# Norm products behind 1/rms, later recurrences, one block more ahead, and other buffers for z and g in a hybrid decoder step

### Which function is being tuned?

```python
def _rms(x, w):
    xf = x.astype(jnp.float32)
    out = xf * lax.rsqrt(jnp.mean(xf * xf, axis=-1, keepdims=True) + EPS) * w.astype(jnp.float32)
    return out.astype(x.dtype)

def _swiglu(x, w_up, w_down):
    gate, up = jnp.split(x @ w_up, 2, axis=-1)
    return (jax.nn.silu(gate) * up) @ w_down

def _mixer(h, ...):
    z, xbc, dt, q, k, v, g, gk_lr = _split(h @ w_in, SSD_SPLITS + GLA_SPLITS)
    ...  # causal conv of xbc, chunked SSD and gated linear attention recurrences
    y = y.reshape(bsz, l, D_SSD) * jax.nn.silu(z.astype(f32))
    ...
    o = _rms(o, g_gla).reshape(bsz, l, D_GLA) * jax.nn.silu(g.astype(f32))
    mixed = jnp.concatenate([y, o], axis=-1).astype(h.dtype)
    return mixed @ w_out, ...

def _layer(x, ...):
    x = x + 0.5 * _swiglu(_rms(x, g_ffn1), w_ffn1_in, w_ffn1_out)
    mix, new_state = _mixer(_rms(x, g_mix), ...)
    x = x + mix
    x = x + 0.5 * _swiglu(_rms(x, g_ffn2), w_ffn2_in, w_ffn2_out)
    return x, new_state
```

### What was edited?

ScalarE's products with the gain, which stood between the squares of a norm, now follow 1/rms (`rsqrt`), and the buffers for them are taken there. Ahead of the second half's recurrences stand four empty slots, not one. The second FFN of the first half does six blocks tile by tile ahead, not five. The z and g of the first half leave through buffers 0 to 3, 10 and 11, where 10 and 11 are `t1` and `t2`, and no longer through 4 and 5; the first uses of `t1` and `t2` by the recurrences wait for those stores.

```diff
+OB_ZG = (0, 1, 2, 3, 10, 11)
 OB_GATES, OB_XBC, OB_END, OB_LAST = (0, 1, 2, 3, 6, 7), (0, 1, 2, 3, 4, 5), (0, 1, 2, 3), (0, 1, 2, 3, 5, 7)
...
-HEAD = {(0, 0): 4, (0, 1): 4, (1, 0): 5, (1, 1): 4}
+HEAD = {(0, 0): 4, (0, 1): 4, (1, 0): 6, (1, 1): 4}
...
 def rec_slots(h, offset):
 
-    slots = [[]] * 7 + sample_slots() if h == 0 else [[]]
+    slots = [[]] * 7 + sample_slots() if h == 0 else [[], [], [], []]
     ps = [p for p in CHUNKS[h] if p > 0]
     start = len(slots)
...
-                i["sq"], i["pooled"] = [], {}
-                kcs, bufs = pooled(*u[1:]) if k == "NS" else pooled_end(*u[1:])
-                for kc in range(8):
-                    c["ac"] += 1
-                    i["sq"].append(c["ac"])
-                    if kc in kcs:
-                        take(i, "gb" if k == "NS" else "ob", bufs, ("gx", c["gx"] + 1 + kcs.index(kc)))
-                        c["ac"] += 1
-                        i["pooled"][kc] = i["gb" if k == "NS" else "ob"][-1] + (c["ac"],)
+                c["ac"] += 8
             elif k in ("N1", "Y1"):
                 i["rstd"], rread = rread, {}
-                i["sq"] = self.at[("NS" if k == "N1" else "YS",) + u[1:]]["sq"]
+                i["sq"] = self.at[("NS" if k == "N1" else "YS",) + u[1:]]["ac"]
                 self.bank_rel.append(("ac", c["ac"] + 1))
                 c["pe"] += 1
                 c["ac"] += 2
+                i["pooled"] = {}
+                kcs, bufs = pooled(*u[1:]) if k == "N1" else pooled_end(*u[1:])
+                for n, kc in enumerate(kcs):
+                    take(i, "gb" if k == "N1" else "ob", bufs, ("gx", c["gx"] + 1 + n))
+                    c["ac"] += 1
+                    i["pooled"][kc] = i["gb" if k == "N1" else "ob"][-1] + (c["ac"],)
                 if k == "Y1":
                     y1pe = c["pe"]
...
                     if k != "GD":
-                        take(i, "ob", OB_GATES if u[2] in ("v", 0, 1) else OB_XBC, None)
+                        take(i, "ob", OB_GATES if u[2] in ("v", 0, 1) else OB_ZG if k == "TM" and h == 0 else OB_XBC, None)
...
                 def sums(i, src, n):
                     b = bank(i["pe"])
                     for kc in range(8):
-                        at.wait_ge("ac", i["sq"][kc])
+                        at.wait_ge("ac", i["sq"] + kc + 1)
                         x = mm(b[:, 0:n], onesb, src(kc), kc == 0, kc == 7)
                     x.then_inc(sem["pe"], 1)
...
-                def squares(i, h, ti, dst, gcol):
+                def squares(i, h, ti, dst):
                     t0, n, gsl, xsl = xtile(h, ti)
                     for kc in range(8):
                         at.wait_ge("xk%d" % kc if (h, ti) == (0, 0) else "x1a" if (h, ti) == (0, 1) and kc < 4 else xsem[(h, min(ti, NTILE[h] - 1))], 16)
                         at.wait_ge("dv", i["xr"][kc])
                         act(dst(kc), xT[:, kc, gsl], AF.Square).then_inc(sem["ac"], 1)
-                        if kc in i["pooled"]:
-                            b, until, _ = i["pooled"][kc]
-                            if until:
-                                at.wait_ge(*until)
-                            at.wait_ge("pvg", 16)
-                            act(buf[b][:, 0:n], xT[:, kc, gsl], AF.Copy, scale=pv[:, gcol + kc:gcol + kc + 1]).then_inc(sem["ac"], 1)
...
+                def rsqrt(i, h, ti, gcol):
                     n = xtile(h, ti)[1]
                     at.wait_ge("pe", i["pe"] + 1)
                     for by, upto in i["rstd"].items():
@@ -1197,12 +1190,17 @@
                     act(rstd[:, 0:n], Dk[i["pe"] % 4][:, 0:n], AF.Ln, bias=epst, scale=1.0 / D).then_inc(sem["ac"], 1)
                     at.wait_ge("ac", i["ac"] + 1)
                     act(rstd[:, 0:n], rstd[:, 0:n], AF.Exp, scale=-0.5).then_inc(sem["ac"], 1)
+                    for kc, (b, until, _) in i["pooled"].items():
+                        if until:
+                            at.wait_ge(*until)
+                        at.wait_ge("pvg", 16)
+                        act(buf[b][:, 0:n], xT[:, kc, xtile(h, ti)[2]], AF.Copy, scale=pv[:, gcol + kc:gcol + kc + 1]).then_inc(sem["ac"], 1)
...
                 def ysum(p, b):
                     at.wait_ge("ac", P.dec_ready[p])
                     at.wait_ge("mty", 2 * p)
+                    if p == 0:
+                        at.wait_ge("ob10", 16 * P.kinds[(7, "g")][10])
                     tt(hs(t1), hs(Rk[1][:, 0:512]), bc(E3[:, p, 0:8].unsqueeze(2), [128, 8, 64]), ALU.mult).then_inc(sem["t1"], 1)
                     at.wait_ge("t1", 2 * p + 1)
...
                 def xd(p):
                     at.wait_ge("tz", 2 * p - 1)
                     at.wait_ge("xsb", 2 * p + 1)
+                    if p == 0:
+                        at.wait_ge("ob11", 16 * P.kinds[(7, "g")][11])
                     tt(hs(t2), hs(xs), bc(dsk.unsqueeze(2), [128, 8, 64]), ALU.mult).then_inc(sem["t2"], 1)
                     if p > 0:
...
```

More of the change, by code:

```diff
@@ L549, in __init__ @@
                 i["xfree"] = max(xread[b] for b in cols_of(h, ti))
-                i["pool"] = self.at[("NS", j, h, ti)]["pooled"].get(kc)
+                i["pool"] = self.at[("N1", j, h, ti)]["pooled"].get(kc)
                 by = "gx" if i["pool"] else "dv"
@@ L558, in __init__ @@
                 i["x"] = self.xready[(h, ti, kc)]
-                i["pool"] = self.at[("YS", h, ti)]["pooled"].get(kc)
+                i["pool"] = self.at[("Y1", h, ti)]["pooled"].get(kc)
                 by = "gx" if i["pool"] else "dv"
@@ L1179, in NS @@
                         at.wait_ge("pe", i["sqm"])
-                        squares(i, h, ti, lambda kc: sqm[:, kc, 0:n], (PV_G1, PV_GM, PV_G2)[j])
+                        squares(i, h, ti, lambda kc: sqm[:, kc, 0:n])
                     else:
                         at.wait_ge("pe", i["xfree"])
-                        squares(i, h, ti, lambda kc: X[:, kc, xsl], (PV_G1, PV_GM, PV_G2)[j])
+                        squares(i, h, ti, lambda kc: X[:, kc, xsl])
                 def YS(i, h, ti):
@@ L1188, in YS @@
                     at.wait_ge("pe", i["y1"])
-                    squares(i, h, ti, lambda kc: sqm[:, kc, 0:n], PV_GF)
-                def rsqrt(i, h, ti):
+                    squares(i, h, ti, lambda kc: sqm[:, kc, 0:n])
+                def rsqrt(i, h, ti, gcol):
                     n = xtile(h, ti)[1]
@@ L1199, in rsqrt @@
                     act(rstd[:, 0:n], rstd[:, 0:n], AF.Exp, scale=-0.5).then_inc(sem["ac"], 1)
+                    for kc, (b, until, _) in i["pooled"].items():
[3 more added lines that the diff above has]
+                        act(buf[b][:, 0:n], xT[:, kc, xtile(h, ti)[2]], AF.Copy, scale=pv[:, gcol + kc:gcol + kc + 1]).then_inc(sem["ac"], 1)
                 def N1(i, j, h, ti):
-                    rsqrt(i, h, ti)
+                    rsqrt(i, h, ti, (PV_G1, PV_GM, PV_G2)[j])
                 def Y1(i, h, ti):
-                    rsqrt(i, h, ti)
+                    rsqrt(i, h, ti, PV_GF)
                 def free(i, kind, k=0):
```

### What did one profiled run look like?

How to read it: one execution, slowest core, us unless ns; L and a number is a source line. 1 busy time by engine, 2 the same in 40 slices (tenths; PEclk the granted TensorE clock), 3 DMA queues, 4 the chain that set the end, 5 groups by cost and what they waited for, 6 DMA issues and landing times.

```text
span 1454.2 us, 25261 instructions; the slowest of 8 cores (1438.0 to 1454.2 us)
## 1 busy us (share of the span) xinstructions
PE 1357.8 (93%) x7718; PEld 722.3 (50%) x7789; DVE 856.2 (59%) x1613; ACT 539.9 (37%) x1263; POOL 379.9 (26%) x512
## 2 busy tenths in 40 slices
PE   4899999899789999999889977999999999999996
PEld 1344444344346566665445433444444555665664
DVE  1444454547468667776855655666676554554656
ACT  3201001568433233435667554333423442103025
POOL 1000010201224344443510343444444220100002
PEclk9899999999899999999999999999999999999998
DMA  8954544376598857575566862775765333635533
GB/s 185 219 83 69 78 69 60 69 164 149 145 184 224 198 110 124 109 144 99 90 149 152 178 146 55 137 145 102 153 129 98 60 68 62 119 63 88 96 72 131
DMA packets 107954, 173.62 MB, mean 119 GB/s; under 512 B 26392, under 2 KB 63280, under 8 KB 107824
## 3 DMA queue, kind: packets, MB, share of 16 engines
q0 software_dynamic: 26784, 86.16, 38.7%
q1 hardware_dynamic: 81040, 85.84, 20.0%
HBM read 219.95 MB, written 38.16 MB: 177 GB/s over the span
## 4 chain that ended last, share of the span: by engine, by line
PE 78%; DVE 5%; DMA 5%; ACT 5%; issue 4%; POOL 1%; SPq 1%; DVEq 0%; another core or an unknown queue 0%; ACTq 0%; POOLq 0%
PE pd L903 74%; PE pr L903 2%; DMA b_x<-xT 2%; ACT b_buf L1161 1%; DMA zg_t<-b_buf 1%; DVE b_xn L1419 1%; ACT L1161 1%; DVE b_buf L1419 1%; DMA b_buf<-st_ssd 1%; DVE b_x L1419 1%; ACT b_xn L1161 1%; DMA b_bca<-acum_t 1%; DMA qkb_t<-b_buf 1%; POOL b_bca L1679 0%; PE pr L1108 0%
## 5 line engine op out<-in xcount | busy, mean ns | idle before, releaser
L903 PE MATMUL pd<-b_xn,b_ring 128*128 128x384 bf16 (+3 forms) x4003 | 778.3, 351 | 39.7 <-DVE b_xn L1419 17.7
L903 PEld LDWEIGHTS pd<-b_xn,b_ring 128*128 128x128 bf16 (+1 forms) x4040 | 394.1, 99 | 396.1 <-issue 68.7
L1161 ACT ACTIVATE b_buf<-pd 128x384 f32<-128x384 f32 (+1 forms) x274 | 147.2, 540 | 522.2 <-PE pd L903 469.1
L903 PE MATMUL pd<-b_gT,b_ring 128*128 128x384 bf16 (+2 forms) x1784 | 333.8, 343 | 5.5 <-DVE b_x L1419 3.1
L1419 DVE SCALAR_TENSOR_TENSOR b_buf<-b_buf,pd 128x384 f32<-128x384 f32 (+1 forms) x220 | 133.4, 606 | 309.1 <-ACT b_buf L1161 309.1
L1689 POOL DMA_DIRECT2D b_ring<-wst x186 | 105.3, 566 | 693.3 <-PE pd L903 645.4
L903 PEld LDWEIGHTS pd<-b_gT,b_ring 128*128 128x128 bf16 x1800 | 173.0, 98 | 152.4 <-issue 8.9
L1419 DVE SCALAR_TENSOR_TENSOR b_x<-pd,b_x 128x384 f32<-128x384 f32 (+2 forms) x328 | 191.6, 596 | 79.7 <-PE pd L903 78.7
L1416 DVE TENSOR_TENSOR b_gT<-b_buf,pd 128x384 bf16<-128x384 f32 (+1 forms) x220 | 133.1, 605 | 42.2 <-PE pd L903 33.9
L903 PE MATMUL pd<-b_ring,b_xn 128*128 128x512 bf16 x394 | 94.2, 384 | 1.7 <-DVE b_x L1419 0.7
L1419 DVE SCALAR_TENSOR_TENSOR b_xn<-b_x,b_pv,b_rstd 128x384 bf16<-128x384 f32 (+1 forms) x92 | 74.2, 829 | 24.9 <-ACT b_rstd L1161 23.0
(11 more groups left out here) (154 smaller groups left out, 1047.8 us busy)
## 6 DMA issues: line engine op xcount, KB each, us to landing
b_ring<-wst POOLq DMA_DIRECT2D x120, 512.0 KB, 7.2
b_ring<-wst POOLq DMA_DIRECT2D x32, 384.0 KB, 6.4
b_ring<-wst POOLq DMA_DIRECT2D x32, 320.0 KB, 5.7
zg_t<-b_buf SPq DMA_DIRECT2D x34, 256.0 KB, 5.2
b_bca<-acum_t SPq DMA_DIRECT2D x17, 512.0 KB, 9.5
b_qkb<-qkb_t SPq DMA_DIRECT2D x17, 384.0 KB, 6.8
b_x<-xT SPq DMA_DIRECT2D x3, 1536.0 KB, 17.7
b_xc<-xc_t SPq DMA_DIRECT2D x17, 256.0 KB, 5.9
```

Of the source, the lines that this page charges most:

```text
L903: return e.matmul(out, lhsT=lhsT, rhs=rhs, start=start, stop=stop)
L1161: return e.activation(out=out, in_=in_, func=func, **kw)
```

### How fast was the old version?

| | |
|---|---|
| time, median of 3 | 1456.96 us (1455.57 to 1462.35) |
| time of the profiled execution | 1455.76 us |
| its span on the slowest core | 1454.2 us |
| TensorE busy | 1357.8 us (93%) |
| VectorE busy | 856.2 us (59%) |
| ScalarE busy | 539.9 us (37%) |
| GpSimd busy | 379.9 us (26%) |
| chain that ended last, by engine | PE 78%, DVE 5%, DMA 5%, ACT 5%, issue 4% |
| within it, of the span | DMA `zg_t<-b_buf` 1%, DMA `b_bca<-acum_t` 1%, DVE `b_xn` 1% |

### What happened to the run time?

Run time went down by 0.73%.

The changed kernel took 1447.11 us (median; the kernel before 1460.89 us beside it), a ratio of 0.9927 with a 95% interval of 0.9905 to 0.9948, so about 10.7 us (0.0073 of 1460.89) faster. The profiled execution took 1446.14 us.

What follows compares the result with a forecast made beforehand. TensorE was taken to bound the kernel, so only its gaps and the half clock after them could be won: 6 + 6 + 3 + 1 = 16 us, cut to 12 for reappearing gaps, giving 1445 us, between 1434 and 1456.

Steps and rivals of the forecast that it cites:

- What bounds the kernel, and the total: Whole kernel: TensorE bounds it, busy about 1,358 of 1,454 us, only gaps and half clock recoverable; 12 us less.
- The buffers: Opening of second half's first FFN: buffers 4 and 5 come free earlier; about 5 of 7.4 us, 1 us of clock.
- The slots: Stretch from 822 to 905 us: three more empty slots put the recurrence past xc's reload and behind the squares; 6 us.
- The sixth block: Second FFN of the first half: one more block ahead gives the next norm 3.5 us cover, worth 1 us at most.
- The norms: Norms: ScalarE's copies leave the way to 1/rms, products start sooner; TensorE waits in four or five norms, 3 us in all.
- The strongest way to slower: Norms and recurrences: copies delay ScalarE, GpSimd's products end each norm, denser slots hold TensorE's queue; 8 us, 1465 us, slower 0.08.

### Why was the prediction right in the whole, and where its terms missed?

**The main cause.** The kernel became 10.7 us faster (ratio 0.9927) because TensorE waits less in two places. While the first half's output projection and second FFN run beside the second half's recurrences it gained 6.3 us (241.8 to 235.5 us; its gaps of over 0.3 us went from 16.7 to 12.0 us), and in the stage that opens the second half's first FFN 4.3 us (278.2 to 273.9 us; gaps 13.5 to 11.1 us). In the first place three parts share the gain: four empty slots alone gave 2.7 us, the sixth block alone 2.2 us and the products behind 1/rms alone 1.6 us, all three 6.3 us; the sum is clear of the spread of the cores (238.7 to 243.5 us before, 234.6 to 237.5 us after), the shares, the 1.6 us above all, are less sure. In the second place it is the buffers: that stage took 278.2 to 279.6 us in each of five kernels with z and g in buffers 0 to 5, and 273.2 to 275.1 us in each of five with t1 and t2.

**What bounds the kernel, and the total: right.** The forecast was 12 us less, 1445 us in a range of 1434 to 1456; 1447.11 us came, 10.7 us less by the ratio. TensorE's matmuls were to stay as they were and the gaps to shrink: its busy time went from 1357.8 to 1363.6 us (with 7789 matmul records where there were 7718) while the span fell from 1454.2 to 1444.5 us. ScalarE's and GpSimd's totals were to stay, and did (539.9 and 539.6 us, 379.9 and 378.9 us). That the sum came so near is in part luck: the terms added up to 16 us, of which 4 us were taken off for gaps that reappear elsewhere, with no row for their size, and the terms for the slots and the norms were too large while the one for the sixth block was too small.

**The buffers: right in place and kind.** The forecast took 6 us, of 7.4 us of waits and of clock. The stage gave 4.3 us. One of the two waits (4.23 us, for a silu buffer that a store still held) went, and the clock from 365 to 392 us rose from 0.83 to 1.00 on one core, and from 0.94 to 0.97 in the median over the eight. The other stayed: six buffers are still a ring of six, and ScalarE stood 5.23 us on the store of t1. What makes this wait seems to be the depth of the ring against stores that took 8 to 9 us to land there; that is read from the trace, and no ring of another depth was tried. The buffers alone in the kernel before were not run either; with z and g back in buffers 0 to 5 the changed kernel's stage was 5.6 us longer.

**The slots: right about the wait, too large in the stage.** The forecast said that three more empty slots would put the recurrence behind the reload of xc (a wait of 4.84 us) and behind ScalarE's squares, and took 6 us. The reload's wait did go. But alone the slots gave 2.7 us in that stage, and when they were taken out of the changed kernel the stage grew by 1.3 us only, and the whole took as long (0.9923 against 0.9927). The whole with the slots alone was 5.3 us faster by its ratio (0.9964, with an interval of 3.2 to 7.3 us), near the 6 us, but no stage of the trace shows the other half, so the size of this term stays open within 2.7 to 5.3 us for the slots alone. The squares did move ahead, under the output projection. What the forecast overlooked is the next thing in ScalarE's queue: the recurrence's exponentials now stand between the squares and 1/rms. The timeline of ScalarE after, core 3, with TensorE's sums for this norm:

```profile
838.50 0.63 ACT L1160 ACTIVATE b_xn<-b_x 128x512 bf16<-128x512 f32 x1 [1.10 <-DVE b_x L1414]
...
840.90 1.89 PE L902 MATMUL pd<-b_xn,b_onesb 128*128 128x512 bf16 x8
...
844.93 1.28 ACT L1160 ACT_TABLE_LOAD   x1 [5.80 <-POOL b_eqk L1679]
...
846.95 0.67 ACT L1160 ACTIVATE b_rstd<-pd,b_epst 128x512 f32<-128x512 f32 x1
```

The last square ended at 839.13 us and TensorE's sums at 842.79, but 1/rms began at 846.95, since ScalarE stood 5.80 us for GpSimd's part of the recurrence. After that the products of the norm shared VectorE with the recurrence's, and the FFN opened with waits of 0.46, 2.30 and 2.24 us (core 4). A wait for a reload was traded for waits for the normed tile. That the exponentials' place costs this was read from the trace and not tried by moving them.

**The sixth block: too small by more than half.** The forecast gave it 1 us at most. Alone it shortened the stage by 2.2 us (and the kernel by 2.9 us, ratio 0.9980), and without it the changed kernel's stage was 2.6 us longer, with waits of 2.92 and 2.76 us for the second tile's norm. Before the change these waits were 0.53, 2.30 and 2.74 us, and with the sixth block alone they were gone, with one of 2.82 us for `b_xdt` of the recurrence in their place. The normed tile was late by more than the 1 us that the forecast allowed. The slots' lost size and this one's gained size hid each other in the sum.

**The norms: wrong.** The forecast took 3 us over four or five norms. With the copies put back among the squares the kernel was not slower (0.9908 against 0.9927). Alone they shortened the stage of the recurrences by 1.6 us, and without them the changed kernel's stage was 1.0 us longer, both within the spread of the cores. In the mixer's norm the squares are paced by VectorE's updates of x: ScalarE waited 0.40 to 0.45 us for one before most of them, so copies among them were free. The second step of 1/rms began 3.78 us behind the start of VectorE's last update before it, in both kernels (at 266.04 and 265.52 us on core 4). Behind 1/rms the copies held back a small exponential, and with it VectorE, whose first norm product began 7.16 us behind that update instead of 5.33 (at 268.90 and 267.59 us). This cost little: the 68 us that hold the norm were 0.2 us longer. The stage around it (first half's mixer norm and the start of its projections) was 1.7 us longer, 122.4 us instead of 120.7, but nearly all of that came some 30 us later, where cores run in steps of 1.7 us. With the small exponential put ahead the stage took 120.5 us and the kernel 0.9902, yet with the sixth block alone in the kernel before, where no norm was touched, it took 122.2 us as well. So that the copies made those 1.7 us is not shown.

**The strongest way to slower** named just this, copies between the exponential and ScalarE's next work, with two more effects, 8 us together. It is real: VectorE's first norm product began 1.8 us later against the update ahead of it. What the kernel paid for it that the runs show is 0.2 us, and the 1.7 us of the stage at most; the sign did not turn.

### What carries over to other kernels?

Where a wait ends, ask what stands next in each engine's queue before the gain is booked: here the squares moved ahead, and the recurrence's exponentials moved in front of 1/rms. A copy among squares that are paced by another engine cost nothing here, so look at what it would be put in front of before moving it: in this kernel that was a small exponential that VectorE waited for. When several parts aim at the same late tile, try them both alone and taken away: here the whole's time did not tell which part's term was too large and which too small.

### What did the hardware show that I had not expected?

One stretch without any long wait of TensorE came in steps. From weight load 1150 to 1250 (about 305 to 337 us) the cores took 30.7, 32.4 or 34.0 us and hardly anything between. On the changed kernel all eight cores took 32.4 or 34.0 us, and its granted clock in 315 to 330 us was 0.77 on core 4, where the kernel before had 1.00. Of the kernels with the copies behind 1/rms and the small exponential behind them 29 of 36 cores took one of the longer times. Of the changed kernel with the copies back among the squares, or with the small exponential ahead, 2 of 16 did; but of the kernel before, alone, with the sixth block or with the slots, which all have the copies among the squares, 12 of 24 did. So the copies' place may shift the odds, and it is not the only thing that does. The only larger gaps ahead of it are those of the mixer's norm, some 30 us earlier, and a few of about 1 us; what ties the two I can't say. The Trainium skill, in TensorE: Matmul & The Clock Gate, section "HAM oscillation — how this bites in real kernels", has waits for a DMA throttle the matmuls behind them. The buffers' window agrees on core 4, with a clock of 0.83 with the waits and 1.00 without. There the drop can come later than the wait: with the old buffers back the same core was at 0.98 in 365 to 392 us, with waits that ended at 379 and 390 us, and at 0.93 in 392 to 410 us.

The stores landed later in the busiest stretch. The median of `zg_t<-b_buf`, 256 KB each, was 5.2 us over the whole run before (core 4) and 3.8 us after (core 3), without the stores from t1 and t2, which took 7.7 us; in 355 to 385 us it was 9.3 us before and 8.2 us after. From the DMA view of those 30 us after, core 3 (KB each, median us to landing):

```profile
zg_t<-b_buf SPq DMA_DIRECT2D x6, 256.0 KB, 8.2
b_ring<-wst POOLq DMA_DIRECT2D x3, 512.0 KB, 10.0
...
zg_t<-b_t SPq DMA_DIRECT2D x3, 256.0 KB, 9.3
```

For a DMA issued from GpSimd the Trainium skill, in DMA: Bandwidth & Descriptors, section "Anatomy of one DMA — SWDGE (gpsimd) path", has a fixed 2.0 us plus the bytes over 436 GB/s, by which the weights' 512 KB would be an estimated 3.2 us; here they took 7.2 us over the whole run and 10.0 us in this stretch, with other transfers beside them. The measured numbers decide.
